# Unread products of ones on TensorE in the waits of three norms of a two-block transformer kernel

**Profiler page.** How to read it: one execution, slowest core, us unless ns; L and a number is a source line. 1 busy time by engine, 2 the same in 40 slices (tenths; PEclk the granted TensorE clock), 3 DMA queues, 4 the chain that set the end, 5 groups by cost and what they waited for, 6 DMA issues and landing times.

```text
span 800.3 us, 13595 instructions; the slowest of 8 cores (793.0 to 800.3 us)
## 1 busy us (share of the span) xinstructions
PE 708.7 (89%) x5230; PEld 572.4 (72%) x5230; DVE 530.4 (66%) x944; ACT 440.5 (55%) x674; POOL 176.3 (22%) x239
## 2 busy tenths in 40 slices
PE   0899799999999999899797795899997997798996
PEld 0688668889998889778365564677766895677784
DVE  4647975877774434331664766679867776798886
ACT  6547824746433334321565564667755638677774
POOL 6700046006200001000001599964300000000000
PEclk9989989999999999999999898989997998899998
DMA  8442043323462115346213493567567753799893
GB/s 252 138 139 74 27 138 105 85 90 85 114 141 81 34 48 140 96 127 191 79 55 120 137 303 131 187 209 232 191 222 246 233 185 117 238 302 324 287 319 131
DMA packets 35967, 127.08 MB, mean 159 GB/s; under 512 B 4304, under 2 KB 4960, under 8 KB 35648
## 3 DMA queue, kind: packets, MB, share of 16 engines
q1 hardware_dynamic: 32112, 113.21, 44.0%
q0 software_dynamic: 3792, 13.01, 6.6%
HBM read 121.99 MB, written 4.21 MB: 158 GB/s over the span
## 4 chain that ended last, share of the span: by engine, by line
PE 70%; issue 9%; DVE 8%; POOL 5%; ACT 4%; DMA 4%; SPq 0%; POOLq 0%; ACTq 0%; DVEq 0%
PE PS L1711 12%; PE PS L1702 11%; PE PS L1771 7%; PE PS L1773 6%; PE PS L1772 6%; PE PS L1763 6%; PE PS L1659 4%; POOL diag L951 3%; PE PS L1730 2%; PE PS L1857 2%; DVE wl L1289 2%; DMA raw<-in_w 2%; DVE hl L1334 2%; ACT wh L1024 1%; DMA wide<-in_wide 1%
## 5 line engine op out<-in xcount | busy, mean ns | idle before, releaser
L1289 DVE TENSOR_TENSOR wl<-raw,wh 128x1024 fp32r<-128x1024 f32 x206 | 258.4, 1272 | 83.8 <-ACT wh L1024 81.3
L1024 ACT ACTIVATE wh<-raw 128x1024 fp32r<-128x1024 f32 x206 | 215.7, 1057 | 142.9 <-PE PS L1773 47.6
L1771 PE MATMUL PS<-hh,wh 128*128 128x512 f32 (+2 forms) x288 | 110.4, 383 | 6.0 <-DVE hl L1334 3.3
L1773 PE MATMUL PS<-hh,wl 128*128 128x512 f32 (+2 forms) x288 | 105.4, 366 | 0.0
L1772 PE MATMUL PS<-hl,wh 128*128 128x512 f32 (+2 forms) x288 | 105.3, 366 | 0.0
L1711 PE MATMUL PS<-wh,HOh 128*128 128x512 f32 x184 | 78.7, 428 | 8.7 <-DVE HOl L1337 4.7
L1711 PE MATMUL PS<-wh,HOl 128*128 128x512 f32 x184 | 76.1, 414 | 0.0
L1711 PE MATMUL PS<-wl,HOh 128*128 128x512 f32 x184 | 75.9, 412 | 0.0
L1771 PEld LDWEIGHTS PS<-hh,wh 128*128 128x128 f32 x288 | 56.9, 198 | 15.5 <-DVE hl L1334 3.7
L951 POOL TENSOR_SCALAR diag<-ident,par 128x128 f32<-128x128 f32 x74 | 64.1, 883 | 0.0
L1773 PEld LDWEIGHTS PS<-hh,wl 128*128 128x128 f32 x288 | 56.5, 196 | 9.1
(11 more groups left out here) (342 smaller groups left out, 1298.6 us busy)
## 6 DMA issues: line engine op xcount, KB each, us to landing
raw<-in_w SPq DMA_DIRECT2D x206, 512.0 KB, 5.6
wide<-in_wide POOLq DMA_DIRECT2D x5, 512.0 KB, 5.2
X<-in_x SPq DMA_DIRECT2D x8, 256.0 KB, 6.9
X<-in_x SPq DMA_DIRECT2D x2, 1024.0 KB, 13.3
sqw<-in_x POOLq DMA_DIRECT2D x8, 256.0 KB, 4.3
l_s<-LT POOLq DMA_DIRECT2D x2, 1024.0 KB, 6.1
TT<-t_s POOLq DMA_DIRECT2D x8, 256.0 KB, 6.2
t_s<-TT POOLq DMA_DIRECT2D x2, 520.0 KB, 9.6
```

The lines of the kernel that those rows point to most:

```text
L1024: A(wh[:, c % 4], raw(c), ACT.Copy).then_inc(s["whi"], 1)
L1289: TTo(wl[:, c % 4], raw(c), wh[:, c % 4].bitcast(F32), ALU.subtract).then_inc(s["wlo"], 1)
L1771: mm(dst, wh[:, c % 4, cut], hh[:, k, cols], start=k == 0, stop=False)
L1773: last = mm(dst, wl[:, c % 4, cut], hh[:, k, cols], start=False, stop=k == KT - 1)
```

**Timings so far.**

| what | value |
|---|---|
| three runs, slowest core | 800.26, 805.5, 810.59 us; median 805.5 |
| the profiled execution | 802.11 us; span of its slowest core (core 1) 800.3 us |
| spans of the eight cores | 793.0 to 800.3 us |
| mean granted TensorE clock of the cores | 0.957 to 0.963 of full speed (2.4 GHz) |
| PE busy, PEld, DVE, ACT, POOL | 708.7, 572.4, 530.4, 440.5, 176.3 us |
| chain that ended last | PE 70%, issue 9%, DVE 8%, POOL 5%, ACT 4%, DMA 4% |

**Reference program.**

```python
x = x + concat([o_a, o_b]) @ w_out          # unit o1
h = rmsnorm(x, norm2_w)                     # norm 2 of the kernel
u = causal_dwconv(h @ w_up, ffn_conv_w)     # units gu
x = x + (silu(gate) * up) @ w_down          # unit d1
x = rmsnorm(x, final_norm_w)                # norm 3
h = rms_norm(x, norm1_g)                    # norm 4, folded with norm 3
...                                         # units sig, val, vv, uu and the second mixer
x = x + einsum(mix, w_out)                  # unit o2
h = rms_norm(x, norm2_g)                    # norm 5
x = x + square(relu(h @ w_ff1)) @ w_ff2     # units f1, f2
return rms_norm(x, final_g)
```

**Change tried.** A stage `fill` is added to the planner's list for PE, 23 in all. Each is one fp32 product of the 128 x 128 matrix of ones with a column of ones repeated 256 times, written into the bank of the unit that follows, which nothing reads and the unit's first product overwrites. Nine stand at norm 2, seven each at norms 4 and 5. Of the nine, five need the end of o1 (and the reader of gu's bank), four the first transposes of the norm; of the seven at norm 4, five and two; of the seven at norm 5, three and four. The first product of the next unit is planned after the last of them. At run time the first `fill` of a norm waits for the bank (`bank_free`), the others for nothing but their place in PE's list; none signals.

```diff
+FILLED = ((2, "o1", ("gu", 0), 5, 4), (4, "d1", ("sig",), 5, 2), (5, "o2", ("f1", 0), 3, 4))
...
+FOLLOWING = {r: following for r, _, following, _, _ in FILLED}
...
-                self.put("pe", us, "mm", n, i, after=after)
+                fills = [("fill", r, before + behind - 1) for r, unit, _, before, behind in FILLED if i == 0 and n == LAST[unit,] + 1]
+                self.put("pe", us, "mm", n, i, after=after + fills)
...
+        for r, unit, following, before, behind in FILLED:
+            for j in range(before + behind):
+                put("pe", 0.43, "fill", r, j, after=[self.done((unit,)) if j < before else ("tn", r, 0)] + [reader(*BEFORE[following][0])])
...
-        s = {name: sem("s_" + name) for name in plan.family if name not in ("load", "xload", "again", "conv0")}
+        s = {name: sem("s_" + name) for name in plan.family if name not in ("load", "xload", "again", "conv0", "fill")}
...
+                elif name == "fill":
+                    if stage[2] == 0:
+                        bank_free(FOLLOWING[c])
+                    mm(PS[:, BANK[FOLLOWING[c]][0], 0:256], ones[:], ones[:, 0:1].broadcast_to([P, 256]), start=True, stop=True)
```

**Forecast.** PE was taken to bound the kernel, holding 70% of the chain of waits, its clock halved behind three norms. Gains of 0 + 1.6 + 2.7 = 4.3 us took the median from 805.5 to 801 us, range 794 to 808.

**Effect.** Faster: a run takes 0.74% less time than it did.

The changed kernel takes 798.55 us (median of 12 runs, 795.76 to 811.51), the kernel before, run beside it, 803.37 (median of 12). The ratio is 0.9926, with an interval of 0.9896 to 0.9955: 5.9 us less, 3.6 to 8.4. Runs that a lower clock of one die made slow are left out of every ratio. The profiled execution took 795.85 us (802.11 before); its slowest core is now core 5.

What follows compares the result with a forecast made beforehand.

Steps and rivals of the forecast that it cites:

- rival 2: All three norms: the clock does not heed products of ones, or falls for another reason; time stays at 805.5 us; chance 0.18.
- One fill, 0.43 us: Each added product at the three norms: 0.43 us at full clock, 0.80 us at the low clock as bounds; 0.43 taken.
- The first fill follows within 1.4 us of work that ran at full clock: At each norm: PE's wait ahead of the first fill is that short, so fills were priced at 0.43 us.
- rival 3: Norms 4 and 5: fills run low at 0.80 us each and stand in the way; 811.7 us; chance 0.13.
- Norm 4, 1.6 us (1.2 to 2.7): Behind d1: of 2.7 us won at sig's start, 1.6 us is kept, with 1.2 and 2.7 as bounds.
- the limit of the weights: Behind norm 4, in sig: weight copies through ACT and DVE move by 1.66 us at most; PE waits for the rest.
- The halo products: Norm 4: sig's first halo products start about 0.4 us earlier after DVE's halo row than before the change.
- Norm 2, 0 of 2.45 us: Start of gu: PE arrives 2.45 us earlier but waits for ACT, held by POOL's full list; gain 0, bounds 0 to 2.45.
- Norm 5, 2.7 us (1.9 to 2.8): Start of f1: fourteen products regain full clock, fills cost 0.05 to 0.1 us; 2.7 us won, bounds 1.9 and 2.8.
- The sum: Whole kernel: 0 + 1.6 + 2.7 = 4.3 us gained at the three norms; median forecast 801 us.
- The rule weighed: Three norms: the skill's throttled time times missing clock share, half of 19.3 us, gives back 9.7 us; forecast kept 4.3.
- Rival 1: All three norms: all gains arrive, 7.95 us, so 797.6; chance 0.17, of it 0.03 for half the low time (795.8).

**Why the prediction was right or wrong, point by point.**

- **The clock falls in the waits, and products of ones hold it** (against rival 2, 0.18): shown, on all eight cores at norms 2 and 5. Rival 2 is out, and ones in place of dense data are not the point either, as the identity does the same.
- **One fill, 0.43 us**: five take 2.34 to 2.44 us with their drain wherever PE is at 1.00. Right.
- **"The first fill follows within 1.4 us of work that ran at full clock"**: this failed at norm 4. It was read from core 1, where the residual ended 1.3 us behind d1's last halo product before; after the change the distance is 0.86 to 2.82 us by core, and on the four cores with 1.91 or more the clock fell to 0.50 after all. There the mechanism of rival 3 ran in small: fills of 0.62 to 0.75 us, and halo products that start 2.69 us behind DVE's halo row on core 1 instead of 1.84. Against the kernel before it made no loss, since the clock came back ahead of the halo products; it cost these cores about half of the gain. With the wait that the change itself adds (`bank_free`) taken away and PE filled from the start, no core falls.
- **Norm 4, 1.6 us (1.2 to 2.7)**: 1.65 measured, but as the mean of 2.2 where the clock held and 1.1 where it fell, so the size is right by two errors. On core 5 the first product came 1.95 us earlier behind d1, as forecast (2.0), and the limit of the weights is seen too: sig's 48 products take 12.0 us there instead of 11.4, since PE and its weight loads now wait for DVE's `wl` (waits view of the changed kernel, core 5, 614 to 626 us; the kernel before has no such wait there):

```profile
PEld PS L1719 <- DVE wl L1297: 0.7, 1, 0.7
PE PS L1719 <- DVE wl L1297: 0.3, 1, 0.3
```

The halo products, forecast 0.4 us earlier behind DVE's halo row, came 0.1 earlier (1.73 instead of 1.84 us): the two fills behind the transposes end at 612.3, and ACT's halo copy had been ready at 611.66, so these two stand in the way by 0.6 us.
- **Norm 2, 0 of 2.45 us**: 0.4 in the stage, less than its spread over the cores (about 1 us), and the mechanism is shown three times: POOL's list is as full as it was and as long behind the transfer (79.05 us, 79.2 before), ACT's wait grew by what PE won, and with the list moved 2.15 us arrive.
- **Norm 5, 2.7 us (1.9 to 2.8)**: 3.1, above the upper bound. f1 starts as far behind o2 as before (5.55 and 5.54), and its part of the stage is 53.0 to 53.1 us instead of 56.1 to 56.5, 3.2 less in the mean. Of these 2.6 are the fourteen products (3.34 instead of 5.98 us in the mean of the cores), about as forecast. The other 0.6 is not the clock's: the sum had no term for what the planner does with f1 once fills stand in its list. It groups f1's transposes otherwise: before, four, eight, four and eight stand ahead of PE's four waits, now eight, four, eight and four. A chunk behind four transposes waits 1.44 us for ACT's `relu`, one behind eight 1.00, and the last wait, f2's first for `wl`, goes from 1.53 to 1.39: 4.83 us in all instead of 5.41, on every core. Every kernel with norm 5's fills has the new order, every one without them the old; the new order without fills was not run. The waits for `relu` on core 0, behind o2, before and after (who waited for whom, total, times, longest):

```profile
PE PS L1711 <- ACT relu L1222: 3.9, 3, 1.4
PE PS L1719 <- ACT relu L1230: 3.4, 3, 1.4
```

A loss to weights did not show; f2 is 0.1 us longer.
- **The sum**, 4.3 us against 5.9 (3.6 to 8.4) by the ratio and 5.1 by the stages: the error by the stages is norm 5's and norm 2's 0.4 each, and without the planner's 0.6 norm 5 would have been 0.2 below the forecast. 801 us was forecast from a median of 805.5; the kernel before had 803.37 in the comparison.
- **The rule weighed.** By half of their time, an estimate, the low stretches would have given back 9.7 us. The Trainium skill (TensorE: Matmul & The Clock Gate, section Terms) counts so; by the stages it is 5.1, because a unit that waits for POOL and one that waits for weights don't get shorter with the clock.
- **Rival 1** (797.6) is near the measured 798.55, and its gain of 7.95 us lies within the ratio's 3.6 to 8.4, so the time alone does not shut it out. The trace denies its reason: norm 2's gain did not arrive. It had also named the planner, which may shift products by some tenths of a us: that is where norm 5's 0.6 came from.

**What to carry to other kernels.**

A low clock behind a wait costs only where PE sets the pace afterwards: before filling a wait, look who is late next, here a list of POOL that the planner had counted at 0.58 us an instruction and the trace at 0.88. Give the fillers an output that is free long before, so that they start with the wait and not at its end, and count their price at the lower clock too, since late fillers stand in the way. Where a planner makes the order, look also at what it moves when fillers enter its list. A list made from wrong durations can be worth as much as the clock: moving 74 instructions that nobody needed yet won 4.7 us, a part of it perhaps clock again, against 5.9 for the fills, and only the two together let norm 2's gain through.

**What the runs showed of the hardware.**

- TensorE had a third granted clock, 0.81, in dense stretches on both chips of the experiments, mostly 3 to 20 us long on one and up to 163 us on the other. It came alike on the two cores of a pair, while the next pair of the same die kept 1.00 (cores 4 to 7 above). The Trainium skill (TensorE: Matmul & The Clock Gate, section Seeing it yourself) tells of a limiter of 13/16, 0.8125, that takes the whole die; the level agrees; the extent does not, as here pairs of cores had it alone.
- The length of PE's idle time does not settle alone whether the clock falls: in the kernel with norm 4's fills alone one core kept 1.00 over 2.89 us of it, and two fell after 2.27 and 2.53.
- A diagonal on POOL takes 0.60 us in the median and up to 2.6, in the kernel before, and up to 5.1 when it is made later, beside d1. The Trainium skill (SBUF — State Buffer, section SBUF: two separate sides) says that GpSimd and VectorE lock a pair of ports against each other; that this is the cause was not tried.
